# A mixture-of-experts loop on one core: a branch hint at the head of each turn on four engines

## The chip, the core and the metric

The kernel runs on one core of a Trainium2 chip. The core has a matrix engine (TensorE, PE in the profile; its weight loads are listed apart as PEld), a vector engine (VectorE, DVE), a scalar engine (ScalarE, ACT), a general engine (GpSimd, POOL) and SyncE (SP), which here issues the loads of weights. Each engine has a sequencer of its own that runs its own list of instructions, with its own branches; the engines meet at semaphores. The metric is the time of one execution on the device in microseconds; the median of several runs counts.

## What is computed

Two transformer blocks for 256 tokens of width 1024. The first block has two layers; the feed-forward part of the second layer is a mixture of eight experts, of which each token uses two. The change concerns that part alone:

```python
def swiglu(h, w1, w3, w2):
    return (jax.nn.silu(h @ w1) * (h @ w3)) @ w2

def moe_swiglu(h, router, w1, w3, w2):
    ...
    logits = (ht @ router).astype(jnp.float32)
    top_val, top_idx = lax.top_k(logits, TOP_K)
    gates = jax.nn.softmax(top_val, axis=-1)
    combine = jnp.sum(jax.nn.one_hot(top_idx, N_EXPERTS, dtype=jnp.float32) * gates[..., None], axis=1)
    out = jnp.zeros_like(ht)
    for e in range(N_EXPERTS):
        out = out + combine[:, e:e + 1].astype(ht.dtype) * swiglu(ht, w1[e], w3[e], w2[e])
    return out.reshape(b, s_len, d)
```

An expert has w1 and w3 of 1024 x 3584 and w2 of 3584 x 1024, all in float32: 44 MB, read once.

## The kernel before

The kernel is a sequence of phases. Each is a block in which every engine has its own program, and at the end of a block the engines meet. Weights of all phases come through one ring of seven slots of 1 MB (`Stream`). SyncE issues a load into a slot when the matmuls that read the slot's last content have counted up the slot's semaphore `freed`; the matmuls wait for `loaded`.

In `phase_experts` the eight experts are not written out. Four engines each run a loop over them, a hardware loop with a counter in a register, opened by `Fori`: TensorE (L1818), ScalarE (L1838), VectorE (L1873) with eight turns, and SyncE (L1915) with seven turns, since the last loads are issued behind the loop. Such a loop ends in one instruction that adds to the counter and one that compares and branches back to the head (or falls through). In the trace both ends of a loop carry the line of its `Fori`.

One turn on TensorE: it loads the count of tokens of expert e into a register, and by nested comparisons (`by_count`, L1811) takes one of four forms of the expert's code, for up to 64, 96, 128 or 256 tokens. In the program these forms stand one behind the other, 64 first, right behind the loop's head. In each form the matmuls go in four steps over the 3584 columns: the products with w3 and w1 (`up`, L1676 for 64 tokens, L1683 for 96, L1690 otherwise), transposes (L1712), and the products with w2 (`down`, L1731, L1740, L1747). All forms then jump to a common tail: the gather of the next expert's tokens (L1645) in one of two forms, the scatter of this expert's result (L1799 or L1803) in one of three, and the closing branch. The first matmul of the tail's gather frees the expert's last slot, so when the tail ends the ring holds, or is loading, the first seven items of the next expert.

ScalarE and VectorE have one short body for all sizes: they move products from the accumulators, multiply, and add the scattered result. SyncE's body is 42 loads with their waits.

Of the kernel before, what the change touches and what calls it, by code (L numbers as in the profile page):

```python
# [34 lines left out]
NE = 8  # L35
# [1563 lines left out]
    return out  # L1599

def phase_experts(K, A, M):
    nc, st = K.nc, K.stream
    NF = FFE // P
# [7 lines left out]
    with ExitStack() as ctx:  # L1612
# [14 lines left out]
        def width(x):  # L1627
            return MOE_STEPS[x][1]

        def pair(T, x):  # L1630

            return K.ps[:, 4 + 2 * T:6 + 2 * T, :].rearrange("p a w -> p (a w)")[:, 0:width(x)]

        def turned_home(x):
            return hT if x < NS - 1 else hT_end

        with nc.Block() as block:
            @block.tensor
            def _(pe):
                def gather(e, N, last_item=None):  # L1640
                    for f in range(KT):
                        if f >= 4:
                            pe.wait_ge(s(("xg_act", "xg_dve")[f % 2]), e * (KT // 2) + (f - 4) // 2 + 1)
                        for r in range(NT):
                            mm = pe.matmul(K.ps[:, 4 + f % 4, 0:N], M.hk[:, r, f * P:(f + 1) * P],  # L1645
                                           pick_in[:, r, 0:N], start=(r == 0), stop=(r == NT - 1))
                            if f == 0 and r == 0 and last_item is not None:
                                st.free(mm, last_item)
                        mm.then_inc(s("gathered"), 1)
# [157 lines left out]
                def by_count(tokens, step, sizes):  # L1807
                    if len(sizes) == 1:
                        step(sizes[0])
                        return  # L1810
                    with pe.If(tokens < sizes[0] + 1):  # L1811
                        step(sizes[0])
                    with pe.Else():
                        by_count(tokens, step, sizes[1:])

                pe.wait_ge(s("pick_in"), 1)
                gather(0, L)
                with pe.Fori(0, NE) as e:  # L1818
                    tokens = pe.value_load(M.count[0:1, bass.ds(e, 1)], min_val=0, max_val=L)
                    by_count(tokens, lambda N: expert(e, N), EXPERT_SIZES)  # L1820
                    pe.wait_ge(s("pick_in"), e + 2)
                    pe.wait_ge(s("evB"), e * NS + NS)
                    next_tokens = pe.value_load(M.count[0:1, bass.ds(e + 1, 1)], min_val=0, max_val=L)
                    by_count(next_tokens, lambda N: gather(e + 1, N, m0 + PER - 1), [P, L])
                    pe.wait_ge(s("y_act"), e * 2 + 2)
                    pe.wait_ge(s("y_dve"), e * 2 + 2)
                    pe.wait_ge(s("pick_out"), e + 1)
                    by_count(tokens, lambda N: scatter(e, N), [N for N in EXPERT_SIZES if N != 96])

            @block.scalar  # L1830
            def _(act):
                def take_tokens(e):
                    for f in range(0, KT, 2):
                        act.wait_ge(s("gathered"), e * KT + f + 1)
                        act.activation(xg[:, f, :], K.ps[:, 4 + f % 4, 0:L], ACT.Copy).then_inc(s("xg_act"), 1)

                take_tokens(0)
                with act.Fori(0, NE) as e:  # L1838
                    for x in range(NS):
                        w_ = width(x)  # L1840
                        act.wait_ge(s("u"), e * NS + x + 1)
                        act.wait_ge(s("h0"), e * NS + x + 1)
                        act.activation(u_sb[:, 0, 0:w_], pair(0, x), ACT.Copy)  # L1843
                        act.activation(u_sb[:, 1, 0:w_], pair(1, x), ACT.Copy).then_inc(s("uc"), 1)
                        act.wait_ge(s("g"), e * NS + x + 1)
                        for T in range(NT):
                            act.activation(h[:, T, 0:w_], pair(T, x), ACT.Silu).then_inc(s("silu"), 1)  # L1847
                        act.wait_ge(s("turnedB"), e * NS + x + 1)
                        act.wait_ge(s("evA"), e * NS + x + 1)
                        act.activation(turned_home(x)[:, 1, 0:w_], pair(1, x), ACT.Copy).then_inc(s("evB"), 1)  # L1850
                    act.wait_ge(s("down"), e + 1)
                    for b in (0, 2):
                        act.activation(y[:, b, :], K.ps[:, b, :], ACT.Copy).then_inc(s("y_act"), 1)
                    take_tokens(e + 1)

            @block.vector
            def _(dve):
                def pick_tokens(e):
                    for T in range(NT):
                        x = dve.tensor_scalar(pick_in[:, T, :], M.c("slots"), M.rank[:, T, bass.ds(e, 1)],  # L1860
                                              M.member[:, T, bass.ds(e, 1)], ALU.is_equal, ALU.mult)
                    x.then_inc(s("pick_in"), 1)

                def take_tokens(e):
                    for f in range(1, KT, 2):
                        dve.wait_ge(s("gathered"), e * KT + f + 1)
                        dve.tensor_copy(xg[:, f, :], K.ps[:, 4 + f % 4, 0:L]).then_inc(s("xg_dve"), 1)

                pick_tokens(0)
                dve.sem_inc(s("added"), 1)  # L1870
                dve.sem_inc(s("h0"), 1)
                take_tokens(0)
                with dve.Fori(0, NE) as e:  # L1873
                    pick_tokens(e + 1)
                    for t in range(3):
                        x = dve.scalar_tensor_tensor(out=pick_out[:, t, :], in0=M.rankB[:, bass.ds(e * L, L)],
                                                     scalar=M.c("slot_of")[:, t:t + 1], in1=M.gate[:, bass.ds(e * L, L)],
                                                     op0=ALU.is_equal, op1=ALU.mult)
                    x.then_inc(s("pick_out"), 1)
                    for x in range(NS):  # L1880
                        w_ = width(x)
                        dve.wait_ge(s("uc"), e * NS + x + 1)
                        for T in range(NT):
                            dve.wait_ge(s("silu"), NT * (e * NS + x) + T + 1)
                            v = dve.tensor_tensor(h[:, T, 0:w_], h[:, T, 0:w_], u_sb[:, T, 0:w_], ALU.mult)  # L1885
                        v.then_inc(s("h"), 1)
                        dve.wait_ge(s("h"), e * NS + x + 1)
                        dve.sem_inc(s("h0"), 1)
                        dve.wait_ge(s("turnedA"), e * NS + x + 1)
                        dve.tensor_copy(turned_home(x)[:, 0, 0:w_], pair(1, x)).then_inc(s("evA"), 1)  # L1890
                    dve.wait_ge(s("down"), e + 1)
                    for b in (1, 3):
                        dve.tensor_copy(y[:, b, :], K.ps[:, b, :]).then_inc(s("y_dve"), 1)
                    take_tokens(e + 1)
                    for f in range(KT):
                        dve.wait_ge(s("scattered"), e * KT + f + 1)
                        dve.scalar_tensor_tensor(out=K.xT[:, f, :], in0=K.ps[:, f % 4, 0:L],
                                                 scalar=K.mod[1][:, 0, 40 + f:41 + f], in1=K.xT[:, f, :],
                                                 op0=ALU.mult, op1=ALU.add).then_inc(s("added"), 1)
# [5 lines left out]
            @block.sync  # L1905
            def _(sp):
                def load(n, e):
                    j = n - m0
                    jj, de = j % PER, j // PER
                    slot = n % RING  # L1910
                    sp.wait_ge(st.freed[slot], e * rounds + n // RING)
                    kt, wd, src = moe_piece(A, pieces[jj], e + de)
                    sp.dma_start(st.view(n, kt, wd), src).then_inc(st.loaded[slot], 16)

                with sp.Fori(0, NE - 1) as e:  # L1915
                    for n in range(m0 + RING, m0 + RING + PER):
                        load(n, e)
                st.issued = m0 + RING + (NE - 1) * PER
                st.taken = st.at["pe"] = m0 + NE * PER
                st.issue(sp)  # L1920
# [1143 lines left out]
```

## Time and profile before

| | |
|---|---|
| median of 3 runs | 2394.5 us (2391.95 to 2398.47) |
| the profiled execution, its own time | 2399.57 us |
| its span from the first to the last instruction | 2397.8 us |
| busy in the span: TensorE, weight load, VectorE, ScalarE | 89%, 58%, 29%, 19% |
| mean granted TensorE clock | 0.951 of full speed |
| data moved by DMA | 559.94 MB, a mean of 234 GB/s |
| expert loop in the span | 753 to 1848 us |

The span is one execution; its rows are compared with its own time, and the difference to the median is a constant of that execution. The expert loop is 46% of it. The busy share of TensorE is an average over phases with different limits, so the loop has to be read by itself. Instructions of the sequencers (register, branch, semaphore) don't count as busy time; they are found under their line, with the engine's name and a q.

### The profile page before, as it was taken

Reading aid. Unit: us, or ns where it says so; the run is one execution under the profiler, and the core shown is the slowest. Engines: PE = TensorE matmul, PEld = TensorE weight load, DVE = VectorE, ACT = ScalarE, POOL = GpSimd, SP = SyncE. Lnnn points to the kernel's source line nnn. Section 1 sums busy time; section 2 is a strip of 40 time slices with the busy share of each in tenths; the row PEclk is TensorE's granted clock in tenths of the full one; section 3 lists DMA queues with packets and bytes.
Section 4 is the critical chain, followed back from the end, with each engine's and each line's share of the span. In section 5 each row is a group of like instructions: output and inputs, shape, how many; then the busy total and the mean of one; then the engine's idle time right before and its main releaser. Section 6 shows DMA issues by size and latency. Waiting matters only on the chain. (4 is left out here: it accounts for less than half of the span.)

```text
span 2397.8 us, 32495 instructions
## 1 busy us (share of the span) xinstructions
PE 2130.0 (89%) x13656; PEld 1401.3 (58%) x13657; DVE 688.9 (29%) x1250; ACT 459.3 (19%) x948; POOL 0.2 (0%) x4
## 2 busy tenths in 40 slices
PE   5898899989987997998987879988899799789997
PEld 2687688867875443444432325432454687568886
DVE  1574334226621110020121211111202564731112
ACT  1231100013322111111111211111212313620001
POOL 0000000000000000000000000000000000000000
PEclk7999999989987998999999999999999799999999
DMA  8564567636332984877979999979997264024440
GB/s 323 208 210 142 192 252 248 241 112 204 123 104 83 354 303 169 291 278 276 340 258 405 399 405 357 350 247 408 377 358 276 74 252 157 1 88 141 158 158 18
DMA packets 221675, 559.94 MB, mean 234 GB/s; under 512 B 12752, under 2 KB 111824, under 8 KB 212048
## 3 DMA queue, kind: packets, MB, share of 16 engines
q1 hardware_dynamic: 214528, 547.26, 62.9%
q10 hardware_dynamic: 6992, 10.33, 1.3%
q8 instruction: 133, 2.18, 0.4%
q14 instruction: 22, 0.18, 0.0%
HBM read 556.50 MB, written 1.05 MB: 233 GB/s over the span
## 5 line engine op out<-in xcount | busy, mean ns | idle before, releaser
L1333 PE MATMUL ps<-hT,ring 128*128 128x256 f32 x1408 | 317.0, 384 | 21.5 <-PEq L443 13.7
L1333 PEld LDWEIGHTS ps<-hT,ring 128*128 128x128 f32 x1408 | 270.0, 193 | 64.8 <-issue 17.0
L1683 PE MATMUL ps<-ring,experts_xg 128*32 128x256 f32 x4608 | 269.4, 387 | 27.4 <-issue 14.2
L1885 DVE TENSOR_TENSOR experts_h<-experts_h,experts_u 128x1024 f32<-128x1024 f32 (+1 forms) x64 | 67.0, 1088 | 679.5 <-ACT experts_h L1847 679.5
L1683 PEld LDWEIGHTS ps<-ring,experts_xg 128*32 128x32 f32 x4608 | 155.1, 112 | 135.7 <-issue 38.7
L1676 PE MATMUL ps<-ring,experts_xg 128*64 128x512 f32 (+1 forms) x768 | 161.2, 557 | 48.6 <-DMA ring<-in_moe_w 26.3
L1690 PE MATMUL ps<-ring,experts_xg 128*128 128x512 f32 x352 | 160.4, 609 | 17.3 <-issue 14.1
L1740 PE MATMUL ps<-ring,experts_hT 128*32 128x512 f32 x1152 | 170.0, 593 | 0.0
L1346 PE MATMUL ps<-ffn_h,ring 128*128 128x256 f32 x704 | 159.0, 379 | 0.0
L647 PE MATMUL ps<-hT,ring 128*128 128x256 f32 (+1 forms) x704 | 143.3, 391 | 9.7 <-PEq L443 6.8
L1346 PEld LDWEIGHTS ps<-ffn_h,ring 128*128 128x128 f32 x704 | 133.7, 190 | 18.1
L1676 PEld LDWEIGHTS ps<-ring,experts_xg 128*64 128x64 f32 x768 | 52.9, 139 | 153.1 <-issue 99.8
L647 PEld LDWEIGHTS ps<-hT,ring 128*128 128x128 f32 (+1 forms) x704 | 112.4, 177 | 37.4 <-issue 17.4
L1847 ACT ACTIVATE experts_h<-ps 128x1024 f32<-128x1024 f32 (+1 forms) x64 | 55.2, 915 | 399.6 <-PE ps L1683 163.2
L1690 PEld LDWEIGHTS ps<-ring,experts_xg 128*128 128x128 f32 x352 | 67.1, 195 | 104.5 <-issue 101.6
L1740 PEld LDWEIGHTS ps<-ring,experts_hT 128*32 128x32 f32 x1152 | 46.2, 110 | 110.0 <-issue 107.1
L1731 PE MATMUL ps<-ring,experts_hT 128*64 128x512 f32 x288 | 69.1, 603 | 17.9 <-DMA ring<-in_moe_w 17.9
L1890 DVE COPY experts_hT<-ps 128x1024 f32<-128x1024 f32 x24 | 29.4, 1225 | 152.5 <-PE ps L1712 152.5
L1406 DVE TENSOR_TENSOR ffn_h<-ffn_g,ps 128x256 f32<-128x256 f32 x44 | 18.5, 421 | 173.6 <-ACT ffn_g L1367 163.0
L1850 ACT ACTIVATE experts_hT<-ps 128x1024 f32<-128x1024 f32 x24 | 24.6, 1024 | 219.6 <-DVE experts_hT L1890 219.6
L1843 ACT ACTIVATE experts_u<-ps 128x1024 f32<-128x1024 f32 (+1 forms) x32 | 29.3, 917 | 191.2 <-PE ps L1683 89.7
L294 DVE SCALAR_TENSOR_TENSOR ffn_acc<-ring,silu_c,ffn_acc 128x2048 f32<-128x2048 f32 x28 | 65.8, 2349 | 0.5
(413 smaller groups left out, 2237.3 us busy)
## 6 DMA issues: line engine op xcount, KB each, us to landing
ring<-in_moe_w SPq DMA_DIRECT2D x336, 1024.0 KB, 6.3
ring<-in_ada_w SPq DMA_DIRECT2D x48, 1024.0 KB, 7.0
ring<-in_w_in SPq DMA_DIRECT2D x33, 1024.0 KB, 7.4
ring<-in_ffn_w SPq DMA_DIRECT2D x33, 1024.0 KB, 10.4
ring<-in_w_ada SPq DMA_DIRECT2D x24, 1024.0 KB, 7.4
ring<-in_w_up SPq DMA_DIRECT2D x22, 1024.0 KB, 5.0
ring<-in_w_out SPq DMA_DIRECT2D x12, 1024.0 KB, 7.1
ring<-in_w_down SPq DMA_DIRECT2D x11, 1024.0 KB, 4.8
```

Source lines behind the costliest of these rows:

```text
L294: x = dve.scalar_tensor_tensor(out=acc, in0=w, scalar=c, in1=acc, op0=ALU.mult, op1=ALU.add)
L647: mm = pe.matmul(K.ps[c * rows:(c + 1) * rows, j % 2, 0:width], lhsT(k), rhs(k), start=(k == 0), stop=(k == KT - 1))
L1333: mm = pe.matmul(up(i, j), w[:, k, (i % CT) * P:(i % CT + 1) * P], K.hT[:, k, :], start=(k == 0), stop=(k == KT - 1))
L1346: mm = pe.matmul(K.ps[:, f // 2, (f % 2) * L:(f % 2 + 1) * L], w[:, i % CT, f * P:(f + 1) * P], h[:, i % 2, :], start=(i == 0 and f % 2 == ...
L1676: mm = pe.matmul(K.ps[64 * j:64 * j + 64, 4, 0:w_ // 2], xg[:, k, 0:64], w[:, kk, j * w_ // 2:(j + 1) * w_ // 2], start=first, stop=last)
L1683: mm = pe.matmul(K.ps[32 * j:32 * j + 32, 4 + r // 2, (r % 2) * 256:(r % 2 + 1) * 256], xg[:, k, 32 * t:32 * t + 32], w[:, kk, 256 * c:256 ...
L1690: mm = pe.matmul(K.ps[:, 4 + 2 * T + c, :], xg[:, k, T * P:(T + 1) * P], w[:, kk, 512 * c:512 * (c + 1)], start=first, stop=last)
L1731: mm = pe.matmul(K.ps[64 * j:64 * j + 64, 0, :], src[:, 0, c0:c0 + 64], w[:, q % CT, j * 512:(j + 1) * 512], start=first, stop=last, skip_ ...
L1740: mm = pe.matmul(K.ps[32 * t:32 * t + 32, half, :], src[:, 0, c0:c0 + 32], w[:, q % CT, half * 512:(half + 1) * 512], start=first, stop=la ...
L1847: act.activation(h[:, T, 0:w_], pair(T, x), ACT.Silu).then_inc(s("silu"), 1)
L1885: v = dve.tensor_tensor(h[:, T, 0:w_], h[:, T, 0:w_], u_sb[:, T, 0:w_], ALU.mult)
L1890: dve.tensor_copy(turned_home(x)[:, 0, 0:w_], pair(1, x)).then_inc(s("evA"), 1)
```

## The change

A new function `turns` opens the same loop with `hint_back_edge=True`, and the four loops use it. Counter, bounds and bodies stay as they are.

```diff
+def turns(nc, eng, n):
+    return nc.Fori(0, n, engines=bass.OrderedEngineSet([eng.engine]), hint_back_edge=True)
...
-                with pe.Fori(0, NE) as e:
+                with turns(nc, pe, NE) as e:
...
-                with act.Fori(0, NE) as e:
+                with turns(nc, act, NE) as e:
...
-                with dve.Fori(0, NE) as e:
+                with turns(nc, dve, NE) as e:
...
-                with sp.Fori(0, NE - 1) as e:
+                with turns(nc, sp, NE - 1) as e:
```

TensorE's program at the head of the loop, before (the gather for the first expert, the entry into the loop, the count of tokens, the first comparison and the 64-token form):

```order
L1645 MATMUL ps<-experts_pick_in,moe_hk 128x256 x16
L1818 UNCONDITIONAL_BRANCH
L1818 ISA
L1819 TENSOR_LOAD moe_count
L1819 ISA x2
L1811 COMPARE_AND_BRANCH
```

The same place with the change:

```order
L1651 MATMUL ps<-experts_pick_in,moe_hk 128x256 x16
L1824 UNCONDITIONAL_BRANCH
L1824 BRANCH_PREFETCH_HINT
L1824 ISA
L1825 TENSOR_LOAD moe_count
L1825 ISA x2
L1817 COMPARE_AND_BRANCH
```

The hint is the first instruction of every turn, and nothing else moved; the other three engines show the same single row.

## Rows read from the trace of the kernel before

**Rows 1.** Windows over turns 1, 3 and 4: busy time (instructions) of each engine, clock, DMA.

```profile
core 0: us, PE busy (x) PEld busy (x) DVE busy (x) ACT busy (x) POOL busy (x), PEclk, DMA share, GB/s
898.00:1074.90 176.90, 159.56 (x414) 74.75 (x413) 21.05 (x32) 22.52 (x28) 0.00 (x0) 0.94 0.72 250
1225.20:1341.80 116.60, 90.98 (x434) 32.71 (x432) 20.95 (x32) 22.45 (x28) 0.00 (x0) 0.97 0.92 358
1341.80:1450.20 108.40, 88.17 (x431) 32.03 (x430) 20.76 (x32) 22.44 (x28) 0.00 (x0) 1.00 1.02 402
```

**Rows 2.** Waits of TensorE from 753 to 1848 us: total, times, longest.

```profile
PE ps L1676 <- DMA ring<-in_moe_w: 26.3, 40, 0.9
PE ps L1731 <- DMA ring<-in_moe_w: 21.7, 37, 0.7
PE ps L1683 <- issue: 14.2, 4, 9.2
PE ps L1690 <- issue: 14.1, 1, 14.1
PE ps L1676 <- issue: 12.1, 3, 5.5
```

**Rows 3.** Line L1818, closing branch on TensorE: ns minimum/median/maximum, start us.

```profile
L1818 PEldq COMPARE_BRANCH  x1: 4637/4637/4637, 898.0 to 898.0; - x1
...
L1818 PEldq COMPARE_BRANCH  x1: 4612/4612/4612, 1074.9 to 1074.9; - x1
...
L1818 PEldq COMPARE_BRANCH  x1: 4918/4918/4918, 1225.2 to 1225.2; - x1
...
L1818 PEldq COMPARE_BRANCH  x1: 209/209/209, 1341.8 to 1341.8; - x1
...
L1818 PEldq COMPARE_BRANCH  x1: 4856/4856/4856, 1591.9 to 1591.9; - x1
...
L1818 PEldq COMPARE_BRANCH  x1: 67/67/67, 1848.0 to 1848.0; - x1
```

**Rows 4.** DMA queues, 897 to 903 us and 1846.5 to 1850.5 us: packets, MB, share.

```profile
q8 instruction: 2, 0.03, 3.5%
...
q8 instruction: 1, 0.02, 1.7%
```

**Rows 5.** DMA queues from 1343 to 1450 us, turn 4, the whole list.

```profile
q1 hardware_dynamic: 12167, 42.96, 102.1%
```

**Rows 6.** Timeline of TensorE: start us, us, operation, [idle before <-releaser].

```profile
1222.27 3.62 PE L1803 MATMUL ps<-experts_pick_out,experts_y 128*128 128x256 f32 x16
1231.43 1.12 PE L1676 MATMUL ps<-ring,experts_xg 128*64 128x512 f32 x2 [5.54 <-issue]
...
1343.28 1.08 PE L1676 MATMUL ps<-ring,experts_xg 128*64 128x512 f32 x4 [1.14 <-issue]
...
1851.85 1.35 PE L2849 MATMUL ps<-snorm_sq,const_a 128*128 128x256 f32 x5 [3.25 <-ACT snorm_sq L2825]
```

**Rows 7.** Windows at the start of turns 3, 6 and 4, columns as in rows 1.

```profile
1231.40:1236.00 4.60, 4.57 (x12) 1.49 (x14) 0.00 (x0) 0.00 (x0) 0.00 (x0) 0.51 0.00 0
1598.00:1603.00 5.00, 4.94 (x16) 1.60 (x18) 0.00 (x0) 0.00 (x0) 0.00 (x0) 0.69 0.00 0
1343.30:1348.00 4.70, 4.70 (x22) 1.66 (x24) 1.49 (x4) 0.00 (x0) 0.00 (x0) 1.00 0.97 364
```

**Rows 8.** Closing branches of the other three loops, columns as in rows 3.

```profile
L1838 ACTq COMPARE_BRANCH  x8: 40/45/59, 894.9 to 1844.8; - x8
...
L1873 DVEq COMPARE_BRANCH  x8: 50/56/67, 898.8 to 1848.7; - x8
...
L1915 SPq COMPARE_BRANCH  x7: 40/45/45, 892.4 to 1700.5; - x7
```

**Rows 9.** L1811, branches that choose a form on TensorE: start of turn 1, end of turn 0.

```profile
L1811 PEldq COMPARE_BRANCH  x3: 82/4121/4678, 903.5 to 912.4; - x3
...
L1811 PEldq COMPARE_BRANCH  x1: 3384/3384/3384, 884.6 to 884.6; - x1
```

## What the change is expected to do

> **What bounds the kernel now.** I read the eight turns of the expert loop first, since the diff touches nothing else: the windows over them [rows 1]. Turn by turn they have two limits. Where an expert has few tokens and runs the 64-token form (turns 3, 4 and 6 of 0 to 7) the weights set the pace: the DMA share is 0.92 to 1.02 and TensorE is busy for only 91 of 116.6 us or 88 of 108.4. In turn 1, one of the other five, TensorE is busy for 159.6 of 176.9 us and the DMA share is 0.72. There the time is TensorE's, and any pause of TensorE lengthens the turn one for one.
>
> Next, the waits of TensorE in the stretch of the loop [rows 2]. The waits for weights (26.3 and 21.7 us) belong to the three 64-token turns: L1676 and L1731 are lines of that form, and 48.0 us over three turns is 16 in each. What is left are the rows "issue": 14.2 us in 4 waits, 14.1 in one, 12.1 in 3, that is 40.4 us in eight waits, one per turn. They are the waits ahead of the first matmul of a turn, and the releaser "issue" says that no semaphore and no engine was waited for: the sequencer had nothing to give. Third, what the sequencer did in them. The loop's closing branch, L1818, took 4637, 4612, 4918 and 4856 ns where turns 0, 1, 2 and 5 end, 209 ns where turns 3, 4 and 6 end (three rows alike, one is shown), and 67 ns at the end of turn 7, where it falls through [rows 3]. While one of the long ones ran, the only traffic was two packets of the instruction queue, 0.03 MB, some 16 KB each [rows 4]. So a long branch is a fetch of instructions from memory with the engine standing. The three short ones come after turns that ran the 64-token form, the first behind the loop's head, and the whole 64-token turn 4 moved weights alone: its queue list has no instruction queue [rows 5].
>
> That the stall is on the path shows in the timeline at the start of turn 3: the scatter's matmuls start at 1222.27 and last 3.62 us, and the next matmul starts at 1231.43 after 5.54 us with the releaser "issue" [rows 6]. The weights don't use this time. The ring is full by then, so the DMA share is 0.00 until 1236.0, when the turn has been running for 4.6 us [rows 7]. A slot is freed only by a matmul of the new turn. TensorE and the DMA stand together, and what is taken from the branch comes off the end, in weight-bound turns too.
>
> **The change part by part.** One instruction is added to the head of each loop: 8 executions each on TensorE, ScalarE and VectorE, 7 on SyncE. Nothing is moved or removed.
>
> Off TensorE. The closing branches take 40 to 59 ns on ScalarE, 50 to 67 on VectorE and 40 to 45 on SyncE [rows 8]: they never stall, so there is nothing to win. The hint's own time isn't in this trace; the nearest rows are these short branches, 40 to 67 ns, and I take 50. On ScalarE and VectorE it lies beside TensorE's first matmuls of the turn, 4.6 us in which the other two do nothing [rows 7]; on SyncE it stands ahead of loads that wait for free slots. I put these at zero; without cover each would cost 8 x 0.05 = 0.4 us. A gain from them is excluded, as none of their branches waits. On TensorE the hint stands on the path: 0.4 us, bounds 0.3 and 0.5.
>
> The closing branch on TensorE. If the head's instructions are there when the branch comes, it costs what it costs after turns 3, 4 and 6, 0.209 us. The four long ones add up to 4.637 + 4.612 + 4.918 + 4.856 = 19.02 us, so 19.02 - 4 x 0.209 = **18.2 us** go. What is late next: behind the branch stand the load of the token count and the branches that choose the form (L1811). In turns 3 and 6 these are short, in turns 1 and 2 they fetch too, and that stays: in turn 1 three of them take 82, 4121 and 4678 ns [rows 9]. They start earlier and are not covered by anything, so they take nothing back.
>
> The clock. After the gap ahead of turn 3 the granted clock is 0.51 over 4.6 us, and after that ahead of turn 6 it is 0.69 over 5.0 us. Ahead of turn 4 the gap is 1.14 us and the clock is 1.00 [rows 6, 7]. With 4.7 us taken off, the gaps ahead of turns 3 and 6 become 0.8 us, like that of turn 4, so I take the full clock there: 4.6 x 0.49 + 5.0 x 0.31 = **3.8 us** more. It counts in these weight-bound turns as well, as the first free slot restarts the DMA. The lower bound is zero. Turns 1 and 2 keep gaps of some 9.7 and 4.8 us, and I take no gain there.
>
> The exit. After turn 7 a hint "taken" is wrong. Today the branch falls through in 67 ns, and one instruction packet moves just then although nothing was jumped to [rows 3, 4]. If the hint puts the loop's head in the place of that packet, the code behind the loop comes late: zero to one fetch, 0 to 3.4 us by the shortest long branch, 3384 ns [rows 9]. I take zero, since ahead of the next matmuls TensorE waits 3.25 us for ScalarE anyway [rows 6], and keep 3.4 for the range.
>
> Sum: -18.2 - 3.8 + 0.4 = -21.6 us. The profiled execution took 2399.57 us, 5.1 above the median of the runs, 2394.5; it would come to 2378.0, and the median to 2373.
>
> A rule of the Trainium skill speaks about this place ("Runtime: NRT & Kernel Launch", Instruction fetch mechanics): a taken branch whose target lies outside the current two pages forces a fetch before execution goes on. By that rule all seven taken branches would stall, and a hint that works would give 7 x 4.5 = 32 us. The rows decide against it in three of seven: 209 ns after the 64-token turns.
>
> **The rivals.**
>
> *The head is fetched only at the last moment.* One of the two packets at a long branch moves at the exit as well, without a jump [rows 4]. So the code around the closing branch sets off a fetch of what follows just before the branch is reached, and the hint may do no more than change what that fetch brings. Then the branch still waits, for one packet rather than two. Branches of L1811 that wait for a fetch go down to 3384 ns [rows 9], so this saves 19.02 - 4 x 3.38 = 5.5 us, no clock: 2389. For it: sequencer and fetch stand close together at the branch. Against it: the scatter alone runs for 3.6 us around the branch [rows 6], with the gather ahead of it, time enough for a hint that was given at the head.
>
> *Slower: the hint spoils the 64-token turns.* Their jumps are short because all they need stays in the engine [rows 5]. If the hint brings in the head once more in place of something else, the jump to the tail and the closing branch of turns 3, 4 and 6 fetch as after the other turns: with the jump at 3.38 and the branch at 4.61 us, both from 0.21, that is 3.17 + 4.40 = 7.6 us per turn end [rows 3, 9]. That between turns 3 and 4 lies between two weight-bound turns with 16 us of waiting for weights each [rows 2] and is hidden; the other two count, 15.2 us. With none of the gain this is 2394.5 + 15.2 + 0.4 = 2410. It decides the sign only if at most two of the four long branches become short, as each gives 4.5 us or more. For it: three turns need room at once. Against it: a note costs no room unless something is fetched.
>
> **How the numbers follow.** Forecast (branch short, with the clock): 46%, 2370 to 2380. Last moment: 19%, 2387 to 2391. Nothing: 20%, 2392 to 2397, the spread of the runs. Slower: 15%, about 2410. The range leaves out the last and a little at both ends: 2370 to 2396. A measurement of this kernel tells some 0.3% (7.2 us) from no change, so faster is below 2387: 46% and 5% of the second case, 51%. Within 0.3%: 14% + 18% = 32%. Slower: 15% + 2% = 17%.
>
> **What would show it.** Right: eight closing branches on L1824 (the new number) at or below 0.25 us, the waits "issue" ahead of turns 1, 2, 3 and 6 each shorter by 4.4 to 4.7 us, clock 1.00 at the start of turns 3 and 6, the jumps in the 64-token turns as before. Four branches near 3.4 us would be the second case, four near 4.7 the third, long ones at the end of turns 3, 4 and 6 the last. Wrong in any case if the branches that choose the form become longer by what the closing branch loses: the fetch would only have moved on.

## The result and the profile after

The changed kernel takes 2385.41 us at the median of 16 runs (2378.79 to 2389.94), before 2394.66 us (2389.35 to 2399.34, 16 runs). The ratio is 0.9961, 95% interval 0.9952 to 0.9970: 9.3 us faster, where 21.6 were forecast. The sign is as forecast, and the time lies within the stated range of 2370 to 2396 us, but 12 us above the 2373 that the sum gave. The profiled execution took 2389.34 us with a span of 2387.6 us.

First the closing branch of TensorE's loop, which has line L1824 now, turn by turn; columns are ns minimum/median/maximum and start us, one instruction each, and in the last row the eight hints.

```profile
L1824 PEldq COMPARE_BRANCH  x1: 3032/3032/3032, 900.8 to 900.8; - x1
...
L1824 PEldq COMPARE_BRANCH  x1: 3438/3438/3438, 1071.2 to 1071.2; - x1
...
L1824 PEldq COMPARE_BRANCH  x1: 2837/2837/2837, 1222.5 to 1222.5; - x1
...
L1824 PEldq COMPARE_BRANCH  x1: 227/227/227, 1333.1 to 1333.1; - x1
...
L1824 PEldq COMPARE_BRANCH  x1: 3245/3245/3245, 1583.1 to 1583.1; - x1
...
L1824 PEldq BRANCH_PREFETCH_HINT  x8: 36/45/55, 755.7 to 1699.7; - x8
```

Beside [rows 3] the four long branches went from 4.6 to 4.9 us down to 2.8 to 3.4, together from 19.02 to 12.55 us: 6.5 us, not 18.2. The short ones stayed short. So the head still comes late, only less so. While the branch of turn 0 ran, one packet of the instruction queue moved where [rows 4] had two:

```profile
q8 instruction: 1, 0.02, 1.1%
```

The waits of TensorE in the loop, 755 to 1840 us, as in [rows 2] (total, times, longest):

```profile
PE ps L1682 <- DMA ring<-in_moe_w: 24.7, 36, 2.1
PE ps L1737 <- DMA ring<-in_moe_w: 21.3, 36, 0.7
PE ps L1689 <- issue: 13.5, 4, 8.0
PE ps L1682 <- issue: 8.8, 3, 4.0
...
PE ps L1696 <- issue: 7.9, 1, 7.9
```

The eight waits "issue" went from 40.4 to 30.2 us. The largest step is more than a closing branch explains: the wait ahead of turn 1 (now L1696) fell from 14.1 to 7.9 us, while the branch in it fell from 4.6 to 3.0. The branches that choose the form show why; these are the three at the start of turn 1, which [rows 9] has as 82, 4121 and 4678 ns:

```profile
L1817 PEldq COMPARE_BRANCH  x3: 73/238/3767, 904.9 to 909.0; - x3
```

One of the two long ones, the jump to the third comparison, takes 238 ns instead of 4678. That is 4.4 us, two thirds of what all four closing branches gave together.

The granted clock, which [rows 7] has as 0.51 and 0.69 at the start of turns 3 and 6 (window, busy time and instructions of TensorE among others; the third and second number from the end are clock and DMA share):

```profile
1226.70:1231.30 4.60, 4.60 (x22) 1.68 (x24) 0.00 (x0) 0.00 (x0) 0.00 (x0) 1.00 0.15 21
...
1587.80:1592.80 5.00, 4.98 (x12) 1.52 (x14) 0.00 (x0) 0.00 (x0) 0.00 (x0) 0.50 0.00 0
```

Turn 3 has its full clock, turn 6 lost more of it than before. Behind the loop nothing changed: the first matmul of the next phase still follows 3.25 us after the last one, with ScalarE as releaser, as in [rows 6].

```profile
1843.52 2.93 PE L2855 MATMUL ps<-snorm_sq,const_a 128*128 128x256 f32 x6 [3.25 <-ACT snorm_sq L2831]
```

Now the sum can be made anew. From the first instruction of turn 0 to the last closing branch the loop took 1848.0 - 753.0 = 1095.0 us; now it takes 1839.6 - 755.7 = 1083.9 us, 11.1 less. Closing branches give 6.5 and the third comparison 4.4. The eight hints take some 0.8: from the end of the closing branch to the next register instruction it was 0.06 us (once 0.10), and with the hint it is 0.15 to 0.22. The clock takes some 3 us back. These are the first 20 us of turns 2, 3 and 6, before and then with the change (the last three numbers are clock, DMA share, GB/s):

```profile
1084.80:1104.80 20.00, 17.93 (x292) 0.89 0.61 215
1231.40:1251.40 20.00, 16.73 (x66) 0.89 0.68 245
1598.10:1618.10 20.00, 16.76 (x70) 0.92 0.71 255
...
1079.90:1099.90 20.00, 17.93 (x252) 0.78 0.55 201
1226.70:1246.70 20.00, 16.77 (x76) 1.00 0.79 291
1587.80:1607.80 20.00, 17.95 (x62) 0.77 0.65 235
```

As an estimate, 20 us times the difference of the clock, turn 3 gains 2.2 us, turn 2 loses 2.2 and turn 6 loses 3.0. So 6.5 + 4.4 - 0.8 - 3.0 = 7.1 of the 11.1 us are accounted for. The waits for weights fell from 48.0 to 46.0 us; what is left is not placed. Turn by turn this fits: counted from one closing branch to the next, turns 2 and 6 became longer, from 150.3 to 151.3 and from 114.2 to 116.3 us, although the branches at their start lost 1.2 and 1.6 us.

### The profile page after: what moved, and what is told of

Read it like the earlier page. It is cut to its first block and busy times, and to the rows that moved or that the text cites. A ratio compares the mean times of both kernels' runs of the same rounds, so it can differ in the third digit from the quotient of the medians.

```text
span 2387.6 us, 32526 instructions
## 1 busy us (share of the span) xinstructions
PE 2135.5 (89%) x13656; PEld 1405.3 (59%) x13657; DVE 688.7 (29%) x1250; ACT 459.3 (19%) x948; POOL 0.2 (0%) x4
## 5 line engine op out<-in xcount | busy, mean ns | idle before, releaser
L1696 PE MATMUL ps<-ring,experts_xg 128*128 128x512 f32 x352 | 160.1, 608 | 11.1 <-issue 7.9
L1696 PEld LDWEIGHTS ps<-ring,experts_xg 128*128 128x128 f32 x352 | 66.9, 194 | 98.1 <-issue 95.2
L647 PE MATMUL ps<-ring,hT 128*128 128x256 f32 (+1 forms) x256 | 55.3, 368 | 11.2 <-DMA ring<-in_w_in 11.2
```

The costliest lines, as they stand in the source:

```text
L647: mm = pe.matmul(K.ps[c * rows:(c + 1) * rows, j % 2, 0:width], lhsT(k), rhs(k), start=(k == 0), stop=(k == KT - 1))
L1696: mm = pe.matmul(K.ps[:, 4 + 2 * T + c, :], xg[:, k, T * P:(T + 1) * P], w[:, kk, 512 * c:512 * (c + 1)], start=first, stop=last)
```

## The experiments

```diff
+def turns(nc, eng, n, hint, slot=None):
+    head = {eng.engine: slot} if slot is not None else None
+    return nc.Fori(0, n, engines=bass.OrderedEngineSet([eng.engine]), hint_back_edge=hint, head_slot=head)
```

Counted in the program as built, the closing branch stands 13 places short of a whole number of blocks behind the head when there is a hint. So with the head at place s it stands at about s - 13 of its block (187 for 200, 127 for 140), and for 8 near the end of the block before.

**On which engine the hint works.**

```diff
-with pe.Fori(0, NE) as e:
+with turns(nc, pe, NE, True) as e:
```

> The hint on TensorE's loop alone. Theory (the hint saves the second-last moment of TensorE's closing branch and nothing else matters): the four long closing branches take 2.8 to 3.5 us as in the changed kernel, and the time is that of the changed kernel, 9 us below before. Rival (part of the gain, or a loss that hides gain, comes from the hints on the other three engines): the time differs from the changed kernel by more than 2 us.

```diff
-with act.Fori(0, NE) as e:
+with turns(nc, act, NE, True) as e:
-with dve.Fori(0, NE) as e:
+with turns(nc, dve, NE, True) as e:
-with sp.Fori(0, NE - 1) as e:
+with turns(nc, sp, NE - 1, True) as e:
```

> The hint on ScalarE, VectorE and SyncE, not on TensorE. Theory: closing branches on TensorE stay at 4.6 to 4.9 us, the third comparison at the start of turn 1 stays at 4.7 us, and the time is that of before, within 2 us. Rival (the other engines' hints matter, for example by fewer fetches that compete with TensorE's): 2 us or more below before.

With TensorE's hint alone the ratio is 0.9955 (0.9940 to 0.9969), not to be told from that with all four. With the other three alone it is 0.9990 (0.9978 to 1.0001). The eight closing branches of TensorE there go up to 5002 ns, and the branches at the start of turn 1 fetch twice:

```profile
L1825 PEldq COMPARE_BRANCH  x8: 67/2482/5002, 899.9 to 1846.1; - x8
...
L1818 PEldq COMPARE_BRANCH  x3: 82/3940/4758, 905.7 to 914.5; - x3
```

The gain is TensorE's, and so is the short third comparison.

**Where the closing branch stands.** In the trace of before, and in the changed one, the jump over the last scatter form comes some 0.5 us ahead of the closing branch and a packet starts 1.0 to 1.5 us behind that jump. My theory now: the hint doesn't start a fetch, it changes what the fetch brings that starts when the branch's block is entered, and here that is too late. Then the place of the blocks must decide.

```diff
-with turns(nc, pe, NE, True) as e:
+with turns(nc, pe, NE, True, 235) as e:
```

> The changed kernel, with the loop's head on TensorE laid at place 235 of an instruction block of 256, so that the block with the closing branch is entered some 5 us ahead of that branch, during the gather, and not 0.45 us ahead of it. Theory (the fetch that the hint steers is the one that starts when the block of the closing branch is entered): the fetch is done in time, the four long closing branches fall to 0.2 us, and the time is some 12 us below the changed kernel and some 20 us below before. Rival (the hint only saves the packet that went ahead of the head's, the head's own fetch starts with the branch): closing branches stay at 2.8 to 3.5 us and the time within 3 us of the changed kernel.

The control has `turns(nc, pe, NE, False, 235)` and plain loops on the other engines.

> The kernel before, without hints, with the loop's head on TensorE at the same place 235. Shows what the layout does alone. Theory: the head is still fetched by the branch, 3.4 to 4.9 us at four turn ends, and the time is within 4 us of before. Rival (the place of the blocks is what matters, not the hint): as fast as the hinted kernel at this place.

With the hint at place 235 the time is 2374.97 us, ratio 0.9919 (0.9904 to 0.9934), twice the gain of the change. Without a hint the same place gives 1.0016 (0.9996 to 1.0036). The four long closing branches, hinted:

```profile
L1825 PEldq COMPARE_BRANCH  x1: 680/680/680, 893.6 to 893.6; - x1
...
L1825 PEldq COMPARE_BRANCH  x1: 1324/1324/1324, 1058.9 to 1058.9; - x1
...
L1825 PEldq COMPARE_BRANCH  x1: 981/981/981, 1206.3 to 1206.3; - x1
...
L1825 PEldq COMPARE_BRANCH  x1: 846/846/846, 1564.5 to 1564.5; - x1
```

and without the hint, the first two of the four, the second being the longest:

```profile
L1825 PEldq COMPARE_BRANCH  x1: 3354/3354/3354, 898.3 to 898.3; - x1
...
L1825 PEldq COMPARE_BRANCH  x1: 3601/3601/3601, 1074.0 to 1074.0; - x1
```

Hint and place together do what neither does alone. At this place a packet starts in the scatter with and without the hint, 1.3 to 1.5 us ahead of the four long closing branches without it and 1.0 to 1.6 us ahead with it. Without the hint another packet starts 1.0 us after the branch has begun, and the branch waits for it; with the hint the next one starts after the branch has ended. So the rival that the head's fetch starts with the branch is out. That the hint changes what the first packet brings is the reading that fits; what a packet holds is not recorded. The branches didn't reach 0.2 us as I had expected: the packet starts only 1.6 us ahead of the branch of turn 0, later than where I had placed the entry into the block, and 1.0 us ahead in turn 1, where the branch took 1324 ns.

The plain kernel's branches at this place are some 5 us shorter in sum than in [rows 3], and its time shows none of it. Two things take it back in the profiled execution. The eight waits "issue" are only 2.0 us shorter, 38.4 us against 40.4, as the one ahead of turn 1 grew from 14.1 to 15.8. And the clock is lower in the first 20 us of turns 2, 3 and 6, where before had 0.89, 0.89 and 0.92:

```profile
1083.10:1103.10 20.00, 17.93 (x244) 0.77 0.56 198
1230.50:1250.50 20.00, 17.97 (x64) 0.78 0.66 229
1596.30:1616.30 20.00, 17.97 (x64) 0.83 0.71 249
```

That is an estimated 6.4 us of work; turn 1, at 0.93 over its first 25 us where before had 0.82, gives 2.7 back.

**Does the hint itself start a fetch?** Here TensorE's loop is written out so that the hint stands behind the four forms, at the start of the common tail, 10 us ahead of the closing branch.

```diff
 by_count(tokens, lambda N: expert(e, N), EXPERT_SIZES)
+late.mark()        # the hint's new place; none at the head
 pe.wait_ge(s("pick_in"), e + 2)
```

> The changed kernel with TensorE's hint not at the head of the turn but at the start of the common tail, ahead of gather and scatter, about 10 us before the closing branch; the other three hints as in the change. Theory (the hint only notes the target, and the fetch starts at a fixed place of the program near the branch): the four closing branches take 2.8 to 3.5 us and the time is that of the changed kernel, about 2385. Rival (a hint starts a fetch when it is executed if its target isn't there; at the head it found its target there and did nothing but change the later packet): the closing branches fall to 0.2 us and the time to about 2374.

2385.26 us, ratio 0.9963 (0.9950 to 0.9976), and closing branches up to 3333 ns: the changed kernel again. A hint that is given 10 us ahead, behind a form that made the long branch necessary, brings the head no sooner than one that is given at the head. So executing the hint starts no fetch that helps the branch. The third comparison is short here too, 235 ns.

**More places.** My next theory was that the steered packet starts where the middle of the branch's block is passed. The edit is the same with another number, 8 or 40, and for the control `False, 8`.

> The changed kernel with the loop's head on TensorE at place 8 of its block of 256 instructions. At place 235 the packet that the hint steers began when the scatter's instructions were half through, 1.4 to 1.7 us ahead of the closing branch, and the branch still took 0.68 to 1.32 us. Theory (the steered fetch starts where the sequencer passes the middle of the block that holds the closing branch): at place 8 that point lies ahead of the scatter, the packet starts about 1 us earlier, the four closing branches take 0.2 to 0.4 us, and the time is that at place 235 or up to 4 us less, about 2372. Rival (it starts where the block is entered): at place 8 the block is entered in the gather, some 5 us ahead; also 0.2 us. Rival 2 (it starts at the branch): 2.8 us or more.

> The kernel before, without hints, with TensorE's loop head at place 8: the control for the hinted kernel there. Theory: closing branches of 3.3 to 4.9 us at four turn ends, the time within 4 us of before, the third comparison at the start of turn 1 fetches (4 to 5 us).

> The changed kernel with the loop's head on TensorE at place 40, so that the closing branch stands some 30 places behind the start of its block. Theory (the hint acts where the middle of the branch's block is passed): the branch is reached before that point, the hint brings nothing, the four closing branches take 3.3 us or more as without a hint, and the time is within 5 us of before. Rival (the hint acts where the block is entered): the block is entered some 0.5 us ahead of the branch, which then takes 2.8 to 3.4 us, like the changed kernel.

Place 8 gives 0.9924 (0.9911 to 0.9938), with closing branches of 633 to 1050 ns, not the 0.2 to 0.4 us that the theory wanted; its control without a hint has 0.9989 (0.9977 to 1.0000), with closing branches of 3.4 to 3.6 us and a third comparison of 4.7 us. Place 40 gives 1.0006 (0.9997 to 1.0015): the whole gain is gone, with the hint in place. Its rows, the jump over the last scatter form at the end of turn 0, the closing branch behind it, and the start of turn 1:

```profile
L1818 PEldq COMPARE_BRANCH  x1: 1123/1123/1123, 898.1 to 898.1; - x1
...
L1825 PEldq COMPARE_BRANCH  x1: 3302/3302/3302, 899.3 to 899.3; - x1
...
L1818 PEldq COMPARE_BRANCH  x3: 85/3774/4689, 903.7 to 912.2; - x3
```

The jump, which takes 0.2 to 0.3 us elsewhere, takes 1.1 us, which fits a packet in the scatter that brings the branch's own block, not the head. The four long closing branches take 2962 to 3413 ns, nearer to the rival's range, and the time is the theory's, so this run doesn't part them. It shows something else: closing branches as in the change, and yet no gain. The jump takes 0.88 to 1.30 us at all five turn ends after long turns, some 3.7 us more in sum, and the third comparison takes 4689 ns, as without a hint.

> The changed kernel with TensorE's loop head at place 200. Counting instructions in the built program, the closing branch then stands at place 187 of its block, and the middle of that block lies in the scatter form for 256 tokens, which no turn runs; the sequencer passes it with the jump over that form, some 0.5 us ahead of the closing branch. Theory (the steered packet starts when the middle of the branch's block is passed): four closing branches of 2.8 to 3.5 us as in the change. Rival (it starts at the jump into the scatter, wherever the block lies): 0.6 to 1.3 us as at places 235 and 8.

> The same at place 216: the middle of the branch's block lies in the last few instructions of the scatter that the long turns run. Theory: the packet starts 0.3 to 0.9 us earlier than in the change, closing branches of 1.5 to 2.9 us, between those at 200 and at 235. Rival (start at the jump into the scatter): 0.6 to 1.3 us.

> The same at place 140: the closing branch stands at place 127, just ahead of the middle of its block. Theory: the middle is not passed ahead of the branch, so the packet in the scatter brings no head and the four closing branches take 2.9 us or more, and one packet more moves than in the change, so the third comparison at the start of turn 1 takes 4 to 5 us again as at place 40. Rival (start at the jump into the scatter): 0.6 to 1.3 us and a short third comparison.

The theory of the middle falls in all three. Their eight closing branches and the entry into the loop (nine instructions, minimum/median/maximum) at places 200, 216 and 140:

```profile
L1825 PEldq COMPARE_BRANCH  x9: 80/232/1046, 748.2 to 1820.7; - x9
```

```profile
L1825 PEldq COMPARE_BRANCH  x9: 80/232/802, 757.1 to 1834.5; - x9
```

```profile
L1825 PEldq COMPARE_BRANCH  x9: 80/227/1012, 753.1 to 1819.3; - x9
```

All are near 1 us or below, as at 235 and 8. One execution each took 2370.22, 2383.68 and 2368.91 us beside 2395.18 of before. Place 216 is 13 us behind place 200 with shorter branches; 9 of them lie ahead of the loop, whose first branch comes at 757.1 us and not at 748.2, and one execution can't tell why. What fits all seven places is simpler: where the block is laid by hand, a packet starts in the scatter, at five places 1.0 to 2.1 us ahead of the closing branch and at place 40 some 2.5 us ahead. If the branch's block has been entered by then, that packet brings the head (five places). If not, it is the next one that does, and that is the last moment (place 40 and the change as it is). That is a reading of seven places, and what sets the start of that packet stayed open.

**A version that is faster than both.** Place 140 with the hint on TensorE alone.

```diff
-with pe.Fori(0, NE) as e:
+with turns(nc, pe, NE, True, 140) as e:
```

> The best single look so far (place 140) with the hint on TensorE's loop alone, timed. Theory by now (the hint turns the first packet that starts after the block of the closing branch has been entered; at place 140 that packet starts 1.7 us ahead of the branch): four closing branches of 0.6 to 1.1 us, a short third comparison at the start of turn 1, full clock at the start of turns 3 and 6, 2372 us, within 4 us of the kernels at places 235 and 8, 20 to 25 us below before. Rival (the single look at place 140 was luck, the place makes the gain vary): closing branches above 2.5 us, or a time above 2382.

2370.10 us against 2395.07, ratio 0.9887 (0.9869 to 0.9904): 25 us. Closing branches, the start of turn 1, and the clock at the start of turns 3 and 6 (these windows open 0.9 and 0.8 us ahead of the first matmul):

```profile
L1825 PEldq COMPARE_BRANCH  x9: 80/227/855, 751.1 to 1820.3; - x9
...
L1818 PEldq COMPARE_BRANCH  x3: 73/233/4014, 898.1 to 902.5; - x3
```

```profile
1211.90:1216.50 4.60, 3.72 (x18) 1.00 0.01 4
1569.30:1574.30 5.00, 4.20 (x20) 1.00 0.11 11
```

Here the terms can be added: the closing branches of 855, 762, 727 and 807 ns give 15.9 us, the third comparison 4.4, the clock at the start of turns 3 and 6, as the prediction priced it, 3.8, less 0.8 for the hints. That is 23.3 of 25.0 us measured; clock in the other turns is not in this sum.

**Why the third comparison became short.** Its code stands right behind the 96-token form, which turn 0 has run to its end. What lies between are the packets of the tail and of the next turn's head. I counted the packets of the instruction queue from the jump into the tail of turn 0 to the fetch for the second comparison, in before (884.8 to 906.5 us), and in the changed kernel (887 to 907.5 us):

```profile
q8 instruction: 6, 0.10, 2.3%
```

```profile
q8 instruction: 5, 0.08, 1.7%
```

The same count at place 235 is five with the hint (242 ns) and six without (5038 ns), and at place 40 six, with the hint (4689 ns). So the long jump goes with the sixth packet, not with the absence of a hint. That the sixth pushes out what turn 0 left behind is the reading that fits; no run put in or took out a packet by itself.

## Why the prediction was right and wrong

**What bounds the loop: right for the whole, not for each turn.** Eight waits "issue", one per turn; 10.2 us came off them and 11.1 us off the loop. But "comes off the end" failed in turns 2 and 6, where the clock took it back. By the Trainium skill's rule on branches ("Runtime: NRT & Kernel Launch", Instruction fetch mechanics) the three short closing branches should fetch as well. They take 227 ns with the change and 209 without, so here the trace decides against it, and the price of seven stalls was rightly not taken.

**The closing branch: wrong.** This is the step that failed: "If the head's instructions are there when the branch comes" was priced as if that were given. 18.2 us were forecast and 6.5 measured. What happens is the rival "the head is fetched only at the last moment": one packet where there were two, branches of 2.8 to 3.4 us. I had a sign of it in [rows 4], a packet that starts without a jump close to the branch, and gave it 19%. What I set against it, that the tail leaves time enough for a hint given at the head, was the mistake: the run with the hint in the tail shows that the time since the hint does not count. What counts, as far as the seven places show, is whether the block with the branch has been entered when the packet in the scatter starts.

**"That stays": wrong, and in my favour.** I wrote that the branches that choose the form would still fetch in turn 1. One of them stopped, worth 4.4 us, and by the count of packets above a fetch that isn't made spared this later one. Without it the time would be near the 2389 of that rival. So it is in part luck that 2385 lies inside the range: it is in none of the bands that were given a chance, and it needed a gain that the prediction had excluded.

**The clock: wrong, and what came true was luck.** Full clock in turns 3 and 6 was forecast because the gaps would shrink to 0.8 us, worth 3.8 us and zero at the least. The gaps shrank to 3.59 and 4.01 us, and the clock cost some 3 us. Turn 3 did keep its full clock, but not for the reason given. With the hint on TensorE alone, the same program on that engine, the gap ahead of turn 3 was 3.92 us and the clock fell:

```profile
1213.10:1217.70 4.60, 4.60 (x12) 0.50 0.00 0
```

With the hint in the tail a gap of 3.94 us ahead of turn 3 kept the full clock, and one of 3.64 us ahead of turn 6 did not. In turn 6 of the changed kernel it got worse than before. Before, the clock fell late in a gap of 5.43 us and was up again early in the turn:

```profile
1594.50:1596.00 1.50, 0.00 (x0) 1.00 0.00 0
1596.00:1598.00 2.00, 0.00 (x0) 0.93 0.04 8
1598.00:1600.50 2.50, 2.44 (x6) 0.50 0.00 0
1600.50:1601.50 1.00, 1.00 (x6) 0.69 0.00 0
```

With the change it fell just ahead of the first matmul, and the low stretch lay on the work:

```profile
1586.80:1587.80 1.00, 0.00 (x0) 0.53 0.09 16
1587.80:1592.80 5.00, 4.98 (x12) 0.50 0.00 0
1592.80:1594.00 1.20, 1.20 (x6) 0.63 0.00 0
```

At the level 0.50 (1.2 of 2.4 GHz) the work missed 2.5 x 0.50 + 1.0 x 0.31 = 1.6 us before and 5.0 x 0.50 + 1.2 x 0.37 = 2.9 us after: 1.4 us lost here, and 3.0 over 20 us, as the clock fell once more behind this stretch. A gap that is made shorter, but not short enough, can cost clock. At places 235, 8 and 140, with gaps of 1.3 to 1.6 us, both turns start at full clock.

**Off TensorE: right.** The hints there take 31 to 61 ns and the closing branches 44 to 90 ns, little more than in [rows 8]; three hints alone change nothing that can be told. On TensorE the hints cost some 0.8 us, above the bounds of 0.3 and 0.5. **The exit: right.** After turn 7 the branch falls through in 80 ns, and the wait behind it is 3.25 us as before. **The slower rival** didn't come: the jumps in the 64-token turns stayed near 0.2 us in every kernel.

## What to carry to other kernels

In this kernel the hint for the closing branch paid most where the block with that branch was entered well ahead of it, and least where the last jump landed a few instructions before it. So place and hint are to be tuned together: try a few places of the loop's head, with the plain loop at the same place as control. Read the duration of the closing branch and the total beside it, as branches that were 5 us shorter without a hint, or 6 us shorter at place 40, gave no time. Look at the branches behind it too, as a packet saved may spare another one, and at the clock at the start of each turn. Hints on engines whose closing branch is short brought nothing here.

## What the runs showed of the hardware

Executing a hint brought the loop's head no sooner: 10 us ahead or a whole turn ahead, the branch took the same 2.8 to 3.4 us. The closing branch takes 2.8 to 3.6 us when one packet starts after it has begun, 4.6 to 5.0 us with two, 0.5 to 1.3 us with the hint at the five places where a packet started 1.0 to 2.1 us ahead of it, and 0.21 to 0.24 us after a 64-token turn, with no packet. TensorE's sequencer kept the code of a whole 64-token turn, as the queue list of [rows 5] has no instruction packet. In turn 1 the third comparison was short where five packets had come since the jump into the tail of turn 0, and long where six had. After gaps of 3.6 to 4.1 us the granted clock stayed full in some executions and fell to half on the work in others. And the head's place in its block, an edit that changes no instruction of the body, moved the hinted kernel between 2370 and 2397 us.
